# Attention loop: gate products gathered between the two transposes, and scores issued ahead of values

## What was changed

A step no longer splits its gate chunks in two. All of them stand between the transposes of pair a and those of pair b. Behind the transposes of b come the scores of the pairs of two steps later (in the last two steps there are none), and the values of a and b come last. Nothing else is changed; the other engines keep their order.

```diff
             for i in range(N_STEPS):
                 a, b = 2 * i, 2 * i + 1
-                n = len(GATE_STEPS[i]) // 2
                 transposes(a)
-                for chunk in GATE_STEPS[i][:n]:
+                for chunk in GATE_STEPS[i]:
                     gate_chunk(*chunk)
                 transposes(b)
-                for chunk in GATE_STEPS[i][n:]:
-                    gate_chunk(*chunk)
-                outputs(a)
-                outputs(b)
                 if i + 2 < N_STEPS:
                     scores(a + 4)
                     scores(b + 4)
+                outputs(a)
+                outputs(b)
```

## The program it belongs to

```python
s_loc = jnp.einsum('bnqkgd,bnskd->bnkgqs', qb, kb).astype(jnp.float32) * scale
s_loc = jnp.where(valid[None, :, None, None], s_loc, NEG)
s_ctx = jnp.einsum('bnqkgd,blkd->bnkgql', qb, ck).astype(jnp.float32) * scale
...
p = jax.nn.softmax(jnp.concatenate([s_loc, s_ctx, s_sink], axis=-1), axis=-1)
...
out = jnp.einsum('bnkgqs,bnskd->bnqkgd', p_loc, vb) + jnp.einsum('bnkgql,blkd->bnqkgd', p_ctx, cv)
...
def merge_out(ya, yb, ga, gb, w_out_a_l, w_out_b_l, w_o_l):
    return (jax.nn.sigmoid(ga) * (ya @ w_out_a_l) + jax.nn.sigmoid(gb) * (yb @ w_out_b_l)) @ w_o_l
```

## Baseline

| what | before |
|---|---|
| median of three runs | 885.93 us |
| the profiled execution's own time | 886.14 us |
| span in the profile | 884.3 us |
| TensorE matmuls busy (PE) | 873.2 us, 99% |
| TensorE weight loads busy (PEld) | 831.4 us, 94% |
| VectorE busy (DVE) | 704.9 us, 80% |
| ScalarE busy (ACT) | 470.8 us, 53% |
| PE idle in 158 to 296 us, waiting for another engine | 0.3 us for ACT, 0.3 us for DVE |
| DVE busy, 190 to 200 and 200 to 210 us | 9.59 and 9.93 of 10 us |
| granted TensorE clock | 1.00 |

### Its profile

How to read it: one execution, slowest core, us unless ns; L and a number is a source line. 1 busy time by engine, 2 the same in 40 slices (tenths; PEclk the granted TensorE clock), 3 DMA queues, 4 the chain that set the end, 5 groups by cost and what they waited for, 6 DMA issues and landing times. The chain is left out here.

```text
span 884.3 us, 16546 instructions
## 1 busy us (share of the span) xinstructions
PE 873.2 (99%) x6221; PEld 831.4 (94%) x6221; DVE 704.9 (80%) x1342; ACT 470.8 (53%) x980; POOL 122.2 (14%) x155
## 2 busy tenths in 40 slices
PE   7999999999999999999999999999999999999998
PEld 6698888888899999999999999999999999999997
DVE  4667998899788599773877869997777998777987
ACT  6663453777877523432256645554544555545543
POOL 0000000010000000000000132313433322333221
PEclk9999999999999999999999999999999999999999
DMA  9954433542452220328316398868989886898867
GB/s 364 390 221 167 144 118 121 172 129 73 148 167 85 73 72 1 117 75 357 97 38 223 74 204 188 179 162 213 202 189 202 185 184 171 195 204 189 181 152 147
DMA packets 51663, 145.32 MB, mean 164 GB/s; under 512 B 6000, under 2 KB 12416, under 8 KB 50176
## 3 DMA queue, kind: packets, MB, share of 16 engines
q1 hardware_dynamic: 32000, 102.38, 35.2%
q0 software_dynamic: 18864, 41.11, 24.2%
q10 hardware_dynamic: 720, 0.77, 0.2%
HBM read 121.68 MB, written 12.20 MB: 151 GB/s over the span
## 5 line engine op out<-in xcount | busy, mean ns | idle before, releaser
L1361 ACT ACTIVATE w_hi<-stage 128x512 fp32r<-128x512 f32 (+1 forms) x186 | 106.2, 608 | 90.9 <-DMA stage<-stage 45.0
L2083 DVE TENSOR_TENSOR w_lo<-stage,w_hi 128x512 fp32r<-128x512 f32 (+1 forms) x186 | 117.7, 667 | 20.0 <-ACT w_hi L1361 19.6
L2737 PE MATMUL ps<-m_hi,w_hi 128*128 128x320 f32 x304 | 93.9, 309 | 0.0
L2737 PE MATMUL ps<-m_lo,w_hi 128*128 128x320 f32 x304 | 93.9, 309 | 0.0
L2737 PE MATMUL ps<-m_hi,w_lo 128*128 128x320 f32 x304 | 93.9, 309 | 0.0
L2737 PE MATMUL ps<-h_hi,w_hi 128*128 128x320 f32 x272 | 84.1, 309 | 0.9 <-DVE w_lo L2083 0.9
L2737 PE MATMUL ps<-h_hi,w_lo 128*128 128x320 f32 x272 | 84.0, 309 | 0.0
L2737 PE MATMUL ps<-h_lo,w_hi 128*128 128x320 f32 x272 | 84.0, 309 | 0.0
L2737 PE MATMUL ps<-y_hi,w_hi 128*128 128x320 f32 x264 | 81.7, 309 | 0.0
L2737 PE MATMUL ps<-y_hi,w_lo 128*128 128x320 f32 x264 | 81.6, 309 | 0.0
L2737 PE MATMUL ps<-y_lo,w_hi 128*128 128x320 f32 x264 | 81.6, 309 | 0.0
(11 more groups left out here) (334 smaller groups left out, 2475.1 us busy)
## 6 DMA issues: line engine op xcount, KB each, us to landing
stage<-w_main SPq DMA_DIRECT2D x118, 512.0 KB, 4.2
x<-w_ada SPq DMA_DIRECT2D x21, 512.0 KB, 4.9
stage<-stage POOLq DMA_DIRECT2D x38, 256.0 KB, 5.0
qk<-w_ada SPq DMA_DIRECT2D x7, 1024.0 KB, 13.7
scr<-w_main POOLq DMA_DIRECT2D x28, 256.0 KB, 6.2
y_t<-scr POOLq DMA_DIRECT2D x22, 320.0 KB, 6.7
s_second<-w_main POOLq DMA_DIRECT2D x26, 256.0 KB, 5.9
stage<-w_main POOLq DMA_DIRECT2D x19, 256.0 KB, 6.5
```

What stands on the lines that cost most here:

```text
L1361: act.activation(w_hi[:, slot, at:at + job_half(j) * P], left_stage(op, j), ACT.Copy).then_inc(left_hi[op], 1)
L2083: dve.tensor_tensor(w_lo[:, slot, w], left_stage(op, j), w_hi[:, slot, w].bitcast(F32), ALU.subtract).then_inc(left_lo[op], 1)
L2737: ins = pe.matmul(ps[:, BANK_OF[op], 0:TH], wt[:, slot, w], right(op, part, j, k), start=k == 0 and n == 0, stop=k == half - 1 and n == 2)
```

## Forecast, written ahead of the run

TensorE's own instruction stream was taken to set the pace, with VectorE close behind. From 885.9 us, minus 1.6 for saved switches, plus 0.7 for new waits, came 885.0 us, expected between 883.2 and 888.8.

## Measured

The kernel now needs 0.6% more time.

The changed kernel takes 891.32 us (median; 889.13 to 892.37) against 885.93 us (884.42 to 886.04) before: a ratio of 1.006, with a 95% interval of 1.0047 to 1.0072. It is slower by about 5.4 us. The profiled execution is the one that took 891.32 us; its span is 889.4 us.

The account below looks back on a forecast made before the run.

Parts of the forecast that it names:

- The saved switch gives back 0.08 us in each of 20 steps: On TensorE, four costly switches per loop step instead of five, the second return to gates gone: 1.6 us less.
- New holes cost 0.7 us: Waits from later transposes, exponentials and scans and earlier scores, plus last copies in two steps without scores: 0.7 us more.
- just fits: In the step starting at 186.20 us, scans end by 190.1 us, before pair two's scores at 190.5 us.
- The rival case: Late exponentials and early scores loop through VectorE: 0.3 us in 18 steps, 5.4 us, giving 889.7; chance of slower 0.25.

## Looking back

### Why the prediction was wrong

I forecast 885.0 us, no measurable change, and the kernel took 891.32 us against 885.93, 0.6% more (interval 0.47% to 0.72%). The step that failed is the price of the new waits, 0.7 us in the sum where about 5.4 were measured; the 1.6 us that a saved switch was to give back did not come either.

**The main cause** is the order on ScalarE. Each of the loop's 20 steps works on two pairs of heads and query blocks, a and b. ScalarE's program takes both copies of pair b's transposes before the second exponential of the next pair a. Moving half of a step's gate products ahead of these transposes makes them 0.9 or 1.8 us later, so ScalarE idles (2.28 us in step 2, instead of 0.52) with a ready exponential behind the copies; VectorE waits for that exponential (1.94 us there instead of 0.77); it comes late to the scans of the next scores; and TensorE, which had no hole to speak of in the loop, waits for the scans (2.0 us in its matmuls and 5.0 us in its loads, which run beside matmuls and are only in part lost). With that one exponential put ahead of the copies, and all of the change kept, the kernel took 885.61 us, a ratio of 1.0002 (0.9989 to 1.0015) to the kernel before. That this move might simply speed up any order is unlikely: TensorE's matmuls had waited only 0.6 us in the loop before, and the loop with the change and the move takes 126.6 us against 126.15. The move was not measured in the old order.

**"The saved switch gives back 0.08 us in each of 20 steps": wrong, it gave nothing.** I had counted switches and assumed that new pairings cost no more than old ones. Steps without a new wait took the same time before and after (6.41 and 6.42 us, 7.53 and 7.53). The direct switch from transposes to scores costs 0.17 us more than the one to gates (two transposes took 0.31 us to the next start instead of 0.14), just what the way through the gates had cost: 0.08 behind the transposes and 0.09 in front of the values. All switches of a step cost about 0.45 us together in both orders. The Trainium skill, TensorEngine Tiling (Array Packing), section Key Properties, says that changing the tiling mode drains TensorE. The traces agree in part. Every switch that changes the tile shape cost 0.09 us or more: gates to values, and those between values, scores (64 rows) and transposes (128 rows and columns). Gates to transposes, both of the full shape, cost nothing extra (0.15 us from start to start). But transposes to gates, the same full shape again, cost 0.08 us, so the tile shape is not all of it.

**"New holes cost 0.7 us": right mechanism, wrong size.** I had followed the chain of late exponentials, late scans and early scores and found that it "just fits": in step 3, which began at 186.2 us before the change, I put the end of the scans at 190.1 and the scores at 190.5. I had moved VectorE by the delay alone and left its durations as they were. The delay was right: with GpSimd's copies held back the scans ended 1.75 us later against the step's start, and the step lost only 0.33 us. In the full change they ended 3.3 us later, at 191.5, and TensorE waited. The holes and what they brought measured about 5.4 us instead of 0.7. The rival case that I had named, late exponentials and early scores closing a loop through VectorE, was the true one in kind. I had priced it at 0.3 us in each of 18 steps, 5.4 us in all; that this equals the measured sum is luck. Four steps, 3, 10, 17 and 18, hold 5.7 us, 3.5 of it in step 3 alone, where GpSimd and the clock, neither of them in my price, made most of it; step 6 gave 0.3 us back.

**What I had not seen: GpSimd.** Its two copies of 1024 columns start when the scores of the tenth pair are done. The change issues these scores earlier, so the copies began at 185.0 us instead of 186.4 and fell on VectorE's normalisations (1.66 us instead of 0.88) and on a modulation sum (2.05 instead of 1.28): 1.55 us more in front of the scans. With the copies held back by one more semaphore the kernel took 888.32 us instead of 891.32, 2.8 us over its own reference runs instead of 5.4. The intervals of these two overlap, but the step's own rows are clear: it took 6.75 us instead of 9.93. The Trainium skill, SBUF — State Buffer, section Who interferes with whom, says that VectorE contends with GpSimd for a shared pair of SBUF ports when it runs in a two-port mode (whoever issues first then has the pair for its whole instruction), or when it has two SBUF inputs and GpSimd reads SBUF; with at most one SBUF input outside these modes it does not. The traces agree: scans, which read the scores from PSUM, kept their 0.68 us beside the same copies, and a modulation sum beside GpSimd's memset, which reads nothing, kept its 1.28 us.

**Nor had I seen the clock.** In the profiled execution TensorE was busy 1.32 of 2 us in step 3, then 1.38 of 2, and its granted clock fell from 2.4 to 1.2 GHz; that cost 1.7 us. It is not alike in every execution: the five had mean clocks of 0.997, 0.997, 0.999, 1.000 and 0.999 of full speed, and the one at 1.000 took 889.13 us. So even without it the kernel is slower by some 3 us.

**Which half of the change did it.** With the gates moved alone the kernel took 890.19 us (ratio 1.0054); with the scores moved alone 886.76 us (1.0017, interval 1.0001 to 1.0033). So my view that late exponentials and early scores had to act together was wrong too: the moved gates are enough, as the values then wait for the late copies in place of the scores for the scans. The scores moved alone lose most of their time in a way that the full change hides: ScalarE waits for the later values before its outputs, its next copies are late, and the transposes of pair b wait for their bank (about 0.45 us in each of four steps). The two losses, 4.65 and 1.2 us, come near the 5.4 us of both, but they are made of other waits. The smaller losses of steps 10, 17 and 18 in the full change are transposes that wait for normalised rows (0.31 and 0.47 us) and scores that wait for scans (0.35 us), with waits of weight loads for the same scans in steps 10 and 17; nearly all of it is gone with the exponential moved (4.93, 5.22 and 6.48 us, against 4.84, 5.22 and 6.43 before).

### What to carry to other kernels

When an instruction block is moved on one engine, look in the program of every engine that consumes it for work that stands behind that consumer without depending on it: here the place of one exponential, 0.7 us of work, cost over 5 us of time, and moving it ahead of the copies that wait for these transposes made the change free. Price a switch between kinds of matmul by the pair of kinds, from two starts in the trace, and not by counting switches. And list what else the moved semaphores release: an idle engine's copy can land on the one that has no slack.

### What the runs showed of the hardware

- A copy of 128x1024 on GpSimd can more than double short VectorE work in SBUF: two normalisations of 384 columns took 3.15, 2.10 and 1.89 us beside it in three kernels, against 0.75 us alone. In the first of these (scores moved alone) they grew by 2.4 us, more than the two copies' 2.2 us, and GpSimd's memset behind the copies ran beside them too. That memset took 1.16 us instead of 0.94 in the other two kernels, where it began beside the end of a normalisation.
- VectorE's scans from PSUM beside the same copies took 0.68 us as always.
- In one execution two waits of 0.59 and 0.71 us in a dense stream of matmuls were followed by a stretch at 1.2 GHz that cost 1.7 us, more than the waits themselves (1.3 us). The profiled execution of the kernel with the gates moved alone had a hole of 0.69 us too and kept its clock at 2.4 GHz through the loop.
- From two transposes to the next start it was 0.31 us with scores or values behind them and 0.14 us with gate products, whose first then took 0.08 us longer than the next.
